# High weights times both token halves as one product of 512 columns, for the units of query, key, value and of the queries

### What does this kernel compute?

```python
def hybrid_mixer(h, w_in, conv_w, ...):
    proj = h @ w_in
    gq, gk, gv, gate, ga, gb, sq, sk, sv = _split(proj, HYB_SPLITS)
    qkv = causal_short_conv(jnp.concatenate([gq, gk, gv], axis=-1), conv_w)   # 1536 columns
    ...

def _peer(x, wq, subkeys, u_tab, v_tab):
    q = (xf @ wq).reshape(T, PEER_HEADS, 2, PEER_KEY_DIM)                     # 8 heads x 2 x 128
    s = jnp.einsum('thcd,ckd->thck', q, subkeys)
    sv, si = lax.top_k(s, PEER_TOPK)                                          # 16 of 128
    ...
    act = jax.nn.gelu(jnp.einsum('cd,ced->ce', xc, u_tab[ec]))
    return jnp.einsum('ce,ced->cd', act * gc, v_tab[ec])
```

### Which lines change?

The products of high weights with the high and the low tokens become one matmul of 512 columns, whose halves land in the two halves of a PSUM bank; low weights times high tokens is added to the first half. A unit so fills a bank of its own, and a pair takes two. ScalarE copies the low halves of a pair to SBUF (`qkv_low`, `pq_low`), and VectorE adds them to the high halves, in program order behind its part in the halving of the next unit. The last sum of query, key and value stands in `gate_rows`, the last of the queries in a new step `peer_last` ahead of the first expert unit.

```diff
+            s["peer_last"](l)
             for e in range(NEXP):
                 s["peer_u"](l, e)
...
 TensorE:
         def qkv_(p, i):
-            b = 2 + p % 2
-            if i == 0:
-                claim(b)
-            col_unit(bank(b)[:, 256 * i:256 * i + 256], xr)
-            drained[b] = X.act["qkv", p]
+            b = 2 * (p % 2) + i
+            claim(b)
+            wide_unit(b, xr)
+            drained[b] = X.dve["qkv", p]
...
         def peer_q(l, p, i):
-            b = p % 4
-            if i == 0:
-                claim(b)
-            col_unit(bank(b)[:, 256 * i:256 * i + 256], xr)
-            drained[b] = X.act["pq", l, p]
+            b = 2 * ((p + 1) % 2) + i
+            claim(b)
+            wide_unit(b, xr)
+            drained[b] = X.dve["pq", l, p]
 
         def scan(l):
...
-                pe.wait_ge(*X.act["pq", l, p])
+                pe.wait_ge(*X.dve["pq", l, p])
...
 ScalarE:
         def peer_q(l, p, i):
             split()
             if i:
                 act.wait_ge(*done())
-                f(pqT[:, 2 * p:2 * p + 2, :], bank(p % 4).rearrange("p (m t) -> p m t", m=2),
-                  AF.Copy).then_inc(*X.act.up(("pq", l, p)))
+                if p > 1:
+                    act.wait_ge(*X.dve["pq", l, p - 2])
+                f(pq_low[:, p % 2], bank(2 * ((p + 1) % 2), 2)[:, :, 256:512], AF.Copy).then_inc(*X.act.up(("pq low", l, p)))
...
 VectorE:
+        def qkv_sum(p):
+            c, m = p // 2, 2 * (p % 2)
+            dve.wait_ge(*X.act["qkv low", p])
+            tt(hy_cb[c][:, m:m + 2, 3:259], bank(2 * (p % 2), 2)[:, :, 0:256], qkv_low[:, p % 2],
+               ALU.add).then_inc(*X.dve.up(("qkv", p)))
+
         def qkv_(p, i):
             split()
+            if p and i == 0:
+                qkv_sum(p - 1)
...
         def gate_rows(i):
             split()
             if i == 0:
+                qkv_sum(5)
...
+        def peer_sum(l, p):
+            dve.wait_ge(*X.act["pq low", l, p])
+            tt(pqT[:, 2 * p:2 * p + 2, :], bank(2 * ((p + 1) % 2), 2)[:, :, 0:256], pq_low[:, p % 2],
+               ALU.add).then_inc(*X.dve.up(("pq", l, p)))
+
         def peer_q(l, p, i):
             split()
+            if p and i == 0:
+                peer_sum(l, p - 1)
+
+        def peer_last(l):
+            peer_sum(l, 7)
```

More of the change, by code:

```diff
@@ L390, in program @@
     hy_cb = [M.get(4 * 259, (4, 259)) for _ in range(3)]
+    qkv_low = M.get(1024, (2, 2, 256))
     M.back(m1)
@@ L480, in program @@
     skT, i16 = M.get(256, (2, 128)), M.get(16)
+    pq_low = M.get(1024, (2, 2, 256))
     pqT = gmem[:, 0:4096].rearrange("p (i t) -> p i t", i=16)
@@ L1558, in spread @@
                     yield
+        def peer_last(l):
+            pass
         def peer_u(l, e):
@@ L1613, in tensor_program @@
                "layer_norm": layer_norm, "peer_start": peer_start, "peer_q": peer_q, "scan": scan,
-               "router": router, "spread": spread, "peer_u": peer_u, "peer_turn": peer_turn, "peer_v": peer_v,
+               "router": router, "spread": spread, "peer_last": peer_last, "peer_u": peer_u, "peer_turn": peer_turn, "peer_v": peer_v,
                "peer_end": peer_end})
@@ L1705, in qkv_ @@
             if i:
-                c, m = p // 2, 2 * (p % 2)
                 act.wait_ge(*done())
-                f(hy_cb[c][:, m:m + 2, 3:259], bank(2 + p % 2).rearrange("p (m t) -> p m t", m=2),
-                  AF.Copy).then_inc(*X.act.up(("qkv", p)))
+                if p > 1:
+                    act.wait_ge(*X.dve["qkv", p - 2])
+                f(qkv_low[:, p % 2], bank(2 * (p % 2), 2)[:, :, 256:512], AF.Copy).then_inc(*X.act.up(("qkv low", p)))
         def conv(c):
@@ L2465, in ada_norm @@
             split(0)
+        def qkv_sum(p):
[3 more added lines that the diff above has]
+               ALU.add).then_inc(*X.dve.up(("qkv", p)))
         def qkv_(p, i):
             split()
+            if p and i == 0:
+                qkv_sum(p - 1)
         def conv(c):
-            dve.wait_ge(*X.act["qkv", 2 * c + 1])
+            own(X)
             own(C)
```

### What does the profiler show before the change?

How to read it: one execution, slowest core, us unless ns; L and a number is a source line. 1 busy time by engine, 2 the same in 40 slices (tenths; PEclk the granted TensorE clock), 3 DMA queues, 4 the chain that set the end, 5 groups by cost and what they waited for, 6 DMA issues and landing times.

```text
span 2789.3 us, 45195 instructions
## 1 busy us (share of the span) xinstructions
PE 2729.4 (98%) x16988; PEld 2416.6 (87%) x16988; DVE 2200.3 (79%) x3859; ACT 1600.9 (57%) x2775; POOL 85.5 (3%) x154
## 2 busy tenths in 40 slices
PE   8998999999999999999999999999999999999998
PEld 5776887977888989999998888898999999988886
DVE  4766888886665778999887888866799988788887
ACT  3433654344554744778985455555457799755453
POOL 1000101010002000000000000020000000000000
PEclk9999999999999999999999999999999999999999
DMA  8433777774656346766568777762466666687774
GB/s 298 155 115 132 275 253 245 260 253 145 205 193 238 107 137 191 221 211 214 190 198 272 241 243 241 232 206 81 156 211 218 209 206 196 217 267 241 242 242 155
DMA packets 211289, 579.69 MB, mean 208 GB/s; under 512 B 24097, under 2 KB 87873, under 8 KB 210049
## 3 DMA queue, kind: packets, MB, share of 16 engines
q1 hardware_dynamic: 161568, 491.00, 54.1%
q0 software_dynamic: 13792, 53.28, 5.6%
q10 hardware_dynamic: 35712, 32.52, 3.4%
HBM read 541.05 MB, written 35.65 MB: 207 GB/s over the span
## 4 chain that ended last, share of the span: by engine, by line
PE 86%; DVE 9%; ACT 3%; issue 1%; DMA 1%; ACTq 0%; DVEq 0%; POOLq 0%
PE psum L766 85%; DVE gmem L2255 3%; DVE wr L2255 2%; DVE gmem L2258 1%; ACT gmem L1622 1%; DVE xmem L2258 1%; ACT wr L1622 1%; ACT crf L1622 1%; DMA raw<-in_hyb_qkv 0%; PE psum L881 0%; DVE wr L2258 0%; DVE gmem L3168 0%; DVE xr L2255 0%; DVE small L3051 0%; DMA raw<-in_ada_w 0%
## 5 line engine op out<-in xcount | busy, mean ns | idle before, releaser
L2255 DVE TENSOR_TENSOR wr<-raw,wr 128x1024 fp32r<-128x1024 f32 (+1 forms) x814 | 991.2, 1221 | 380.1 <-ACT wr L1622 375.3
L766 PE MATMUL psum<-xr,wr 128*128 128x256 f32 (+1 forms) x9776 | 1282.3, 291 | 3.1 <-DVE wr L2255 2.7
L766 PEld LDWEIGHTS psum<-xr,wr 128*128 128x128 f32 x9776 | 1231.3, 191 | 37.0 <-issue 3.7
L1622 ACT ACTIVATE wr<-raw 128x1024 fp32r<-128x1024 f32 x808 | 845.3, 1049 | 230.2 <-PE psum L766 156.7
L766 PE MATMUL psum<-wr,cr 128*128 128x512 f32 x2064 | 483.0, 389 | 1.8 <-ACT cr L1622 1.8
L766 PEld LDWEIGHTS psum<-wr,cr 128*128 128x128 f32 x2064 | 387.2, 188 | 82.5 <-ACT cr L1622 2.2
L1622 ACT ACTIVATE gmem<-psum 128x512 f32<-128x512 f32 (+2 forms) x303 | 168.9, 570 | 192.8 <-PE psum L766 178.2
L766 PE MATMUL psum<-wr,keep_r 128*128 128x512 f32 x1008 | 243.3, 389 | 0.9 <-DVE wr L2255 0.9
L766 PE MATMUL psum<-wr,xr 128*128 128x512 f32 (+1 forms) x960 | 229.6, 392 | 4.7 <-DVE wr L2255 2.0
L766 PEld LDWEIGHTS psum<-wr,keep_r 128*128 128x128 f32 x1008 | 189.0, 188 | 40.8 <-DVE wr L2255 1.6
L2258 DVE SCALAR_TENSOR_TENSOR oh_r<-cst,keep,keep_r 128x256 fp32r<-128x256 f32 x512 | 213.0, 477 | 0.0
(11 more groups left out here) (178 smaller groups left out, 1736.5 us busy)
## 6 DMA issues: line engine op xcount, KB each, us to landing
raw<-in_uv SPq DMA_DIRECT2D x512, 512.0 KB, 4.8
raw<-in_ffn_in SPq DMA_DIRECT2D x88, 512.0 KB, 4.2
gs<-xmem ACTq DMA_DIRECT2D x248, 128.0 KB, 3.8
xmem<-gs SPq DMA_DIRECT2D x248, 128.0 KB, 4.5
gmem<-in_ada_w POOLq DMA_DIRECT2D x56, 512.0 KB, 4.9
raw<-in_ffn_out SPq DMA_DIRECT2D x44, 512.0 KB, 3.9
raw<-in_ada_w SPq DMA_DIRECT2D x40, 512.0 KB, 4.0
raw<-in_ret_a SPq DMA_DIRECT2D x32, 512.0 KB, 4.8
```

The lines of the kernel that those rows point to most:

```text
L766: ins = pe.matmul(o, a, b, start=first and i == 0, stop=final and i == len(pairs) - 1, skip_group_check=skip)
L1622: return act.activation(o, a, func, **k)
L2255: return dve.tensor_tensor(o, a, b, op)
```

### How long did it take before?

| | |
|---|---|
| time, median of 3 runs | 2793.03 us (2792.84 to 2793.18) |
| the profiled execution | 2791.19 us, span 2789.3 us |
| TensorE (PE) busy | 2729.4 us, 98% of the span |
| VectorE (DVE) busy | 2200.3 us, 79% |
| ScalarE (ACT) busy | 1600.9 us, 57% |
| mean granted TensorE clock | 0.997 |
| chain that ended last, by engine | PE 86%, DVE 9%, ACT 3%, issue 1%, DMA 1% |

### Faster or slower?

Change in run time: +0.92%.

| | before | after |
|---|---|---|
| time, median (range) | 2792.94 us (2792.65 to 2793.18) | 2817.81 us (2814.21 to 2819.74) |
| ratio to before, 95% interval | | 1.0092 (1.008 to 1.0103) |
| span of the profiled execution | 2789.3 us | 2817.1 us |

A forecast was written before the change was run, and what follows sets the result against it. TensorE was taken to set the pace in both query stages; layers of +10.0 and +7.7 us and 2 us for query, key and value summed to +19.7. Forecast 2811 us, 8 times in 10 between 2800 and 2820.

The forecast's parts named there:

- The wait before each scan: Query stages: each scan product waits for VectorE's late sum, so a two-unit period grows 0.63 us, 6 times a layer: 3.8 us.
- The wide unit: TensorE: a unit takes 2.77 us instead of 2.92, saving 0.15 us, or 6.6 us over 44 units if TensorE bound all.
- The first wait: Query stages: the first scan waits for the halving and the sum, 3.9 us in one layer, 1.6 in the other.
- The bank of the first expert unit: End of query stages: the unit claims a bank the last sum must empty, behind a top-16 step: 2.3 us a layer.
- Query, key and value: Stage paced by transfers and a busy VectorE: six added sums of 0.68 us, half of them counted, 2 us.
- The strongest way to the other side: VectorE reaches sums early, no scan or bank waits, 44 units each save 0.15 us: 2787 us; chance of faster 0.04.

### Why was the prediction right, and where its sizes were off?

The forecast was 2811 us, 18 over before, with a range from 2800 to 2820; 2817.81 was measured. The direction and the mechanism were right, and the range held near its upper end.

**The main cause.** The change made TensorE wait for sums that VectorE does late, and it made the kernel 24.9 us slower (2817.81 against 2792.94 us). With each sum of the queries put ahead of VectorE's part in the halving, and nothing else changed, the kernel was at 1.0038 of before instead of 1.0092; with the banks of even and odd pairs exchanged as well, so that the first expert unit need not wait for the last sum, it was at 1.0013 (1.0003 to 1.0023). With the queries left as before and only query, key and value changed, it was at 1.0004 (0.9994 to 1.0013). The wide products, the copies and the additions are all in the kernel with both of these repairs too; what cost the time was the place of the sums and the choice of the bank. Of what is left there (0.1 to 0.2%) the cause was not tried; its sums of query, key and value still stand behind the halving.

**The wait before each scan: right in kind, a quarter too small.** In a regular period TensorE does two units and one scan product. I took the chain copy, halving, low part, sum from the old trace, let the scan wait for its end, and got 0.63 us more for a period. Measured: 6.65 us became 7.50, so 0.85 (33.24 to 37.50 us for five periods in one layer, to 37.66 in the other). Three small terms were short: from the end of the low part at 1047.48 to the scan at 1048.23 there were 0.75 us, where I took 0.68; a scan that starts from a stop held TensorE for 0.88 us instead of 0.81; and the wide unit saved less than I credited.

**The wide unit: mis-sized.** For a unit with products of 512 columns I took a saving of 0.15 us, 2.92 against 2.77 from the feed-forward stage. In the kernel with the sum moved ahead, where no scan waits after the first, a period took 6.48 us against 6.65, so 0.08 us a unit. The 2.92 was half of two units that follow a scan, and the first products behind a scan come slower, while the 2.77 had no scan in front. The last products of the second unit, up to the next scan, are free of that; before, and with the sum moved ahead:

```profile
1031.85 3.28 PE L766 MATMUL psum<-xr,wr 128*128 128x256 f32 x26
```

```profile
1037.76 3.28 PE L769 MATMUL psum<-xr,wr 128*128 128x512 f32 x18
```

The next scan starts at 1034.97 and at 1040.88 us, so both rows take 3.12 us to it: 26 products before, so 2.88 us for a unit of 24, and 18 after, so 2.77 for 16. Like with like the saving is 0.11 us; of the period as a whole 0.08 a unit is left. And it is 41 units and not 44, as the first unit of each of the three stages keeps its 24 products (`early_unit`). That would be 3.5 us at best and not 6.6.

**The first wait: the worst step, and lucky in its sum.** I took 3.9 us in the first layer and, because the weights of the second came sooner in the old trace, only 1.6 there, 5.5 together. Measured were 2.7 us up to the scan in each layer, behind a wait of 2.60 us, so 5.4 together; the difference between the layers was not there, and that the sum fits is luck. I had carried over when the weights landed in the old trace; in the new one the unit ahead of the copy came late in both layers (ScalarE waited 3.51 us for it, 2.14 and 2.15 before) and held up the copy. Why it came late is open. And I left out what such a wait does to TensorE's clock: it fell to 1.2 GHz behind it, and the following period took 9.06 us instead of 7.50, 1.6 us in each layer.

**The bank of the first expert unit: right.** An estimate of 2.3 us a layer; the wait was 2.21 and the piece grew by 2.4. The last pair's sum stood behind a step of the top 16, and the bank it empties was the first that the expert units claim. Exchanging the banks removed the wait. That the clock can fall behind this wait too, as it did with the sum moved ahead, was not in the estimate.

**Query, key and value: a little small.** I took 2 us, half of six sums of 0.68 on a busy VectorE. TensorE's timeline shows 3.0 us in the changed kernel, and 2.0 us in the kernel where only this part was changed, whose time cannot be told from before. How much of it reaches the end, and what in this stage costs it, stays open.

**The sum.** 19.7 us were worked out, 18 forecast (no row stands for the difference), and 24.9 measured. Of the 27.8 us between the two profiled executions, 3.0 lie in query, key and value and 11.7 and 12.0 in the two query stages, for which I had 2, 10.0 and 7.7. The 6 us that the query stages lack are 3.1 for the two falls of the clock and nearly all the rest for the regular periods.

**The strongest way to the other side**, that the sums come early and 44 units bring their saving, was nearly built: with early sums and exchanged banks the query stage of the first layer took 56.54 us against 56.46. What the units saved went to the one wait that was left, 1.21 us before the first scan, where the copy still stands behind weights that come late.

### What carries over to other kernels?

When a result gets one more step, on another engine, look at where that step stands in that engine's program order and add up what stands before it; here a sum that could have been made waited 2.2 us behind a step of the top 16 and a low part that was not needed for another two units, and moving it ahead of the low part alone ended the waits of the regular periods. Ask which consumer comes first behind it, and which stage claims the buffer next, since both waits cost what they last and sometimes a slower clock behind them. A saving of 0.08 us a unit cannot pay for one such wait of 0.8 us every second unit.

### What did the runs show of the hardware that was not expected?

- A wait of 2.60 us was followed by a stretch at 1.2 GHz that cost another 1.6 us, in both layers. A wait of 2.21 us (2.17 in the second layer) was followed by no fall in the kernel as changed (24 products: 3.12 us) and one of 2.21 us by a fall in the kernel with the sum moved ahead (4.51 us; 4.63 in the second layer). What decides between the two was not tried.
- The same 6144 columns of a unit took 2.88 us as 24 products of 256 columns and 2.77 us as 8 of 512 and 8 of 256: fewer and longer products save a little, not more. Behind a scan product both forms take longer, so that a period of two units and a scan fell only from 6.65 to 6.48 us.
